# Attention starts after three of nine key pairs, in a transformer layer on eight cores

## The chip, the cores and the metric

One Trainium2 chip, all eight cores. Each core computes one batch element of a transformer-like layer and no core talks to another. The number that counts is the device time of the slowest core, in microseconds, as the median of several executions. A profiled execution gives the rows that are read here. TensorE (PE) does the matmuls and transposes, ScalarE (ACT) the exponentials and other functions, VectorE (DVE) elementwise work and reductions, GpSimd (POOL) some elementwise work and the weight loads, and SyncE (SP) the other loads and stores.

## What is computed

The reference, cut to the parts that matter here. Sizes: `x` is 2048 x 1024 per core, `ctx` 256 x 1024, 16 query heads of 64 on 4 key/value heads.

```python
h_c = modulate(rms_norm(ctx, g_norm_mix), csh_m, csc_m)
kc, vc = jnp.split(h_c @ w_in_l[:, Q_W:V_END], 2, axis=-1)
kc = rms_norm(to_heads(kc, N_KV_HEADS), g_k)
h_x = modulate(rms_norm(x, g_norm_mix), sh_m, sc_m)
qx, kx, vx, fx, glx = split_in_proj(h_x @ w_in_l)
qx = apply_rope(rms_norm(to_heads(qx, N_HEADS), g_q), cos, sin)
kx = apply_rope(rms_norm(to_heads(kx, N_KV_HEADS), g_k), cos, sin)
k_all, v_all = concat(kc, kx), concat(vc, vx)
attn_x = blocked_attention(qx, k_all, v_all)          # softmax over 2304 keys
mix_x = (g_attn * (attn_x @ w_attn_proj) + g_four * (fourier_mix(fx) @ w_fourier_proj)) @ w_o
x = x + gt_m * mix_x
x = x + gt_f * swiglu(modulate(rms_norm(x, g_norm_ffn), sh_f, sc_f), w_gate_up, w_down)
return rms_norm(x, g_final)
```

The shifts, scales and gates (`sh_m`, `sc_m`, ...) come from `silu(c) @ w_ada`, so no key can be made before the four needed blocks of `w_ada` have landed.

## The kernel before

**Front.** `x` and `ctx` are 18 tiles of 128 rows (`NKT`). SP loads them (`load_x`), ACT takes squares and the inverse root (`square_x`, `rstd_x`), DVE scales (`norm_x`), PE transposes (`turn_first`), and DVE copies the result into `hT` (`first_copy`). POOL waits until the x tile numbered `ADA_AFTER` has landed, then issues the loads of four blocks of `w_ada`, of `w_kv` and of the first half of `w_q`; these convert from 32-bit to 16-bit floats on the way. PE turns the four blocks into columns (`ada_cols`, line 439). Then `hT` is modulated in place, in blocks of four tiles: block 0 by DVE (line 924), block 1 by ACT (line 827), blocks 2, 3 and the context by POOL (line 1299).

**Keys.** Nine key pairs follow (`kv(i)`, `NKP` = 9): a pair is two tiles, 16 matmuls for keys and 16 for values. ACT squares the keys (line 833) and copies the values, DVE multiplies by the rotary tables and reduces (`k_heads`, `k_add`, `k_scale`), ACT makes the inverse root (`rstd_k`), PE transposes (`turn_k`, line 467), ACT copies into `kT` (`turned_k`). The first four query groups are mixed in (`q_mm`, `first_heads`, `first_rotate`, `turn_q`).

**Attention.** A loop of 288 batches (`NB`). Batch b issues `qk(2b+2)` (line 503, two matmuls), the value products of earlier steps (`av`, lines 517 and 519), `qk(2b+3)`, and then a filler. ACT does one exponential of 128 x 1024 per step (line 878). The fillers are the rest of the layer's work that needs no attention result yet: query groups (`q`), Fourier inputs (`f`), later `w_ada` columns (`ac`, `ar`), Fourier transforms (`pq`, `pp`) and the gates and projections (`m0` to `m3`, 24 of 32 groups). `plan()` lays them out one after the other, mostly four matmuls per batch, from batch 0 on; `DONE` and `END` tell every engine when each is finished. In the kernel before the fillers end in batch 283, so that the last four batches have none.

**After attention.** The last eight mix groups (`mix_all`, numbers 24 to 31) run on PE alone. Each group needs its `w_mix` block, loaded by POOL (`mix_load`, line 1253) into one of six slots (`MIX_PLACE`): the load waits until the group that used the slot has finished (`s["m1"]`). Block 27 goes into the slot of group 23. The loads of blocks 28 to 31 stand on POOL's queue behind that of `w_o`, which waits for the end of attention. SP starts eight x tile loads at the same time. Then come projection (`project`), the gated feed-forward (`gate_up`) and the down product (line 754).

Of the kernel before, what the change touches and what calls it, by code (L numbers as in the profile page):

```python
# [38 lines left out]
 hrTq kln krs qsq qhw qred qad qhr qln qra qrs moda modg fps fe fs ff ch che gx gxe pq pqe pp ppd px pxd ar arh ard  # L39
# [24 lines left out]
ADA_AFTER = 9  # L64
# [21 lines left out]
def av_steps(b):  # L86
# [14 lines left out]
def plan():  # L101
# [14 lines left out]
    for L in range(24):  # L116
        for part in (0, 2, 3, 1):
            longs.append(("m%d" % part, L, (L // 8 + 1) * 8 * UB + UB))
        for _ in range((2 if L % 3 == 0 else 1) if nq < 28 else 1):
# [3 lines left out]
    size = dict(q=2, f=2, ac=1, ar=2, pq=1, pp=1, m0=2, m1=2, m2=2, m3=1)  # L123
    shorts = []
# [4 lines left out]
    bank = 0  # L129
    cur, left = None, 0  # L130
    for b in range(NB):
        if left == 0:
# [50 lines left out]
def build(debug=False):  # L183
# [150 lines left out]

    def st(a, n=1):
# [40 lines left out]
    def q_turned(i):  # L376
        return (s["hrTe"], NKP + i + 1) if i < 4 else (s["hrTq"], i - 3)
# [26 lines left out]
    def tensor(h):  # L404
# [39 lines left out]
        def kv(i):  # L444
            bk = 3 + 2 * (i % 2)
            if i < 2:
                w.wait_ge(s["mod"], 1)
            elif i < 4:
                w.wait_ge(s["moda"], 1)
            else:  # L450
                w.wait_ge(s["modg"], i // 2 - 1)
            w.wait_ge(s["d_wkv"], 16)
            for kv_, b in enumerate((bk, bk + 1)):
                take(b)
                for a in range(2):
                    ins = group(bank(b)[:, a * 256:a * 256 + 256], 8, lambda k: h_tile(2 * i + a, k),
                                lambda k: Wkv[:, k, kv_ * 256:kv_ * 256 + 256])
                ins.then_inc(s["vps"] if kv_ else s["kps"], 1)
            leave(bk, (s["hsq"], i + 1), (s["hw"], i + 1))
            leave(bk + 1, (s["ve"], i + 1))  # L460
# [22 lines left out]
        def turn_q(i, b):  # L483
# [1066 lines left out]
```

## Time and profile before

| what | us |
|---|---|
| median of three executions | 1403.44 |
| lowest and highest | 1402.55, 1405.42 |
| the profiled execution | 1405.57 |
| its span on the slowest core (core 3) | 1404.0 |
| spans of the eight cores | 1397.0 to 1404.0 |
| PE busy | 1300.0 (93%) |
| ACT busy | 794.2 (57%) |
| DVE busy | 518.7 (37%) |
| POOL busy | 142.9 (10%) |

PE is busy nine tenths of the span or more from the fifth of the forty slices on. The first three slices (105 us) are the front and the beginning of the keys, where PE has 1, 7 and 7 tenths or so and the DMA engines up to nine tenths. So the two places to read closely are the front with the start of attention, and the few gaps that PE has later. Times below are microseconds from the start of the span of core 3 where nothing else is said.

### The profile page before, as it was taken

To read this page: it belongs to the slowest core of one execution; us is meant where nothing else is said; L and a number is where in the kernel's file an instruction comes from. 1 tells how busy PE (TensorE), PEld (TensorE's weight loads), DVE (VectorE), ACT (ScalarE), POOL (GpSimd) and SP (SyncE) were. 2 spreads that over 40 slices of the span, in tenths; PEclk is the share of its full clock that TensorE was granted. 3 is DMA by queue.
4 is the path that set the end of the run, shared out by engine and by line. 5 is a ranking of instruction groups with operands and counts; after the bars stand their busy time and mean duration, and the time that the engine had idled before them with its cause. 6 is when DMAs were issued, how large, how long until landed. Compare 5 with 4: busy or idle time off the path is not lost.

```text
span 1404.0 us, 28178 instructions; the slowest of 8 cores (1397.0 to 1404.0 us)
## 1 busy us (share of the span) xinstructions
PE 1300.0 (93%) x10768; PEld 646.5 (46%) x10768; DVE 518.7 (37%) x867; ACT 794.2 (57%) x988; POOL 142.9 (10%) x211
## 2 busy tenths in 40 slices
PE   3177999999999999999999998999999999999997
PEld 2165455444454544454444443544444444444443
DVE  4178356655334333232211132862211111224443
ACT  5234888878999999999999941771111111111110
POOL 1050111111112021010000000210000000000000
PEclk9998899999999999999999999999999999999999
DMA  8933332420422024223343387771526413022231
GB/s 252 189 66 80 57 71 56 91 58 9 80 33 49 2 54 80 42 40 55 54 91 69 54 147 167 179 244 41 91 41 110 75 31 60 1 91 106 105 120 60
DMA packets 24180, 115.86 MB, mean 83 GB/s; under 512 B 3569, under 2 KB 3698, under 8 KB 20082
## 3 DMA queue, kind: packets, MB, share of 16 engines
q0 software_dynamic: 9072, 65.54, 26.3%
q1 hardware_dynamic: 14978, 48.52, 10.6%
q8 instruction: 89, 1.46, 0.4%
q14 instruction: 41, 0.34, 0.1%
HBM read 162.81 MB, written 16.78 MB: 128 GB/s over the span
## 4 chain that ended last, share of the span: by engine, by line
PE 79%; DMA 9%; DVE 5%; issue 3%; ACT 3%; SPq 1%; POOL 0%; DVEq 0%; ACTq 0%; POOLq 0%
PE PS L418 44%; PE PS L503 12%; PE PS L754 11%; PE PS L519 10%; DMA x_scratch<-SB 3%; DMA SB<-rope_k 3%; DVE SB L919 3%; ACT SB L878 2%; DMA SB<-x 1%; DMA SB<-w_mix 1%; PE PS L517 1%; PE PS L487 1%; PE PS L622 0%; DVE SB L930 0%; DVE SB L927 0%
## 5 line engine op out<-in xcount | busy, mean ns | idle before, releaser
L418 PE MATMUL PS<-SB 128*128 128x512 bf16 (+1 forms) x3328 | 748.0, 374 | 18.9 <-DVE SB L924 9.2
L878 ACT ACTIVATE SB<-PS 128x1024 bf16<-128x1024 f32 x576 | 561.8, 1024 | 72.6 <-PE PS L503 66.8
L418 PEld LDWEIGHTS PS<-SB 128*128 128x128 bf16 x3328 | 304.1, 98 | 380.3 <-issue 89.9
L919 DVE TENSOR_TENSOR SB<-PS,SB 128x512 f32<-128x512 f32 (+2 forms) x294 | 194.2, 676 | 399.6 <-PE PS L418 253.9
L503 PE MATMUL PS<-SB 64*128 64x512 bf16 x1152 | 225.0, 389 | 6.0 <-ACT SB L878 3.5
L909 ACT ACTIVATE SB<-PS 128x512 f32<-128x512 f32 x88 | 52.4, 597 | 241.2 <-PE PS L418 240.1
L519 PE MATMUL PS<-SB 128*128 128x65 bf16 x4608 | 188.0, 194 | 0.4 <-ACT SB L878 0.4
L519 PEld LDWEIGHTS PS<-SB 128*128 128x128 bf16 x4608 | 159.9, 97 | 52.0 <-issue 51.1
L919 DVE TENSOR_TENSOR SB<-SB 128x512 f32<-128x512 f32 (+3 forms) x210 | 143.0, 693 | 43.1 <-POOL SB L1258 23.5
L754 PE MATMUL PS<-SB 128*128 128x512 bf16 x704 | 152.1, 379 | 1.0 <-DVE SB L919 1.0
L927 DVE SCALAR_TENSOR_TENSOR SB<-SB,PS 128x512 f32<-128x512 f32 x64 | 44.0, 687 | 192.0 <-PE PS L418 192.0
L503 PEld LDWEIGHTS PS<-SB 64*128 64x128 bf16 x1152 | 56.2, 93 | 121.6 <-issue 99.6
L754 PEld LDWEIGHTS PS<-SB 128*128 128x128 bf16 x704 | 68.8, 98 | 84.3 <-issue 1.5
L912 ACT ACTIVATE SB<-SB 128x1024 bf16<-128x1024 f32 x16 | 16.9, 1056 | 138.6 <-DVE SB L919 138.6
L930 DVE COPY SB<-PS 128x512 bf16<-128x512 bf16 (+2 forms) x94 | 48.5, 518 | 88.2 <-PE PS L622 41.5
L425 PE MATMUL PS<-SB 128*128 128x128 bf16 x272 | 27.8, 265 | 55.7 <-DVE SB L923 55.0
L1256 POOL TENSOR_SCALAR SB<-SB 128x1 f32<-128x1 f32 (+1 forms) x60 | 22.0, 366 | 500.3 <-DVE SB L993 255.5
L860 ACT ACTIVATE SB<-PS,SB 128x512 f32<-128x512 f32 x64 | 44.1, 689 | 43.5 <-PE PS L418 32.7
L1258 POOL TENSOR_TENSOR SB<-SB 128x1 f32<-128x1 f32 (+1 forms) x60 | 66.4, 1107 | 8.9
L425 PEld LDWEIGHTS PS<-SB 128*128 128x128 bf16 x272 | 22.4, 119 | 63.5 <-issue 60.0
L1253 POOL DMA_DIRECT2D SB<-w_mix x32 | 18.0, 564 | 320.5 <-PE PS L418 320.5
L927 DVE SCALAR_TENSOR_TENSOR SB<-SB 128x1024 f32<-128x1024 f32 (+3 forms) x27 | 26.4, 991 | 41.9 <-POOL SB L1258 39.4
(68 smaller groups left out, 365.5 us busy)
## 6 DMA issues: line engine op xcount, KB each, us to landing
SB<-w_mix POOLq DMA_DIRECT2D x32, 896.0 KB, 8.1
SB<-x SPq DMA_DIRECT2D x32, 512.0 KB, 13.9
SB<-w_ada POOLq DMA_DIRECT2D x12, 1024.0 KB, 8.4
SB<-w_gu POOLq DMA_DIRECT2D x11, 1024.0 KB, 8.0
x_scratch<-SB SPq DMA_DIRECT2D x16, 512.0 KB, 7.3
SB<-x_scratch SPq DMA_DIRECT2D x16, 512.0 KB, 3.3
out<-SB SPq DMA_DIRECT2D x16, 512.0 KB, 2.6
SB<-w_dn POOLq DMA_DIRECT2D x2, 2048.0 KB, 20.6
```

The costliest lines, as they stand in the source:

```text
L418: ins = h.matmul(out, lhsT=lhs(k), rhs=rhs(k), start=k == 0, stop=k == n - 1 and not more)
L425: ins = h.transpose(out=bank_bf(b)[:, k * 128:(k + 1) * 128], in_=xn[:, k * 128:(k + 1) * 128], identity=ident)
L503: ins = h.matmul(bank(b0 + hh), lhsT=kT[hh * 64:(hh + 1) * 64, p, kt * 128:kt * 128 + 128], rhs=qT[hh * 64:(hh + 1) * 64, qb, c, :], start ...
L519: ins = h.matmul(bank(4 + hh)[:, t * 65:t * 65 + 65], lhsT=PT(n)[:, hh * 512 + t * 128:hh * 512 + t * 128 + 128], rhs=V[:, kt, 2 * p + hh, ...
L754: ins = h.matmul(bank(b), lhsT=acts[i][:, t * 128:(t + 1) * 128], rhs=Wds[0][:, i, nb * 512:(nb + 1) * 512] if i < 16 else Wds[1][:, i - 1 ...
L860: h.activation(out=out, in_=bank(b), func=AF.Tanh, scale=0.5, bias=bgate[:, jb:jb + 1]).then_inc(sem, 1)
L878: h.activation(out=PT(n), in_=bank((n % 2) * 2, 2), func=AF.Exp, scale=1.0).then_inc(s["exp"], 1)
L909: h.activation(out=sg[g % 2], in_=bank(b), func=AF.Silu, scale=1.0).then_inc(s["sg"], 1)
L919: return h.tensor_tensor(out=out, in0=a, in1=b, op=op)
L927: return h.scalar_tensor_tensor(out=out, in0=a, scalar=sc, in1=b, op0=op0, op1=op1)
L930: return h.tensor_copy(out=out, in_=in_)
L1258: h.tensor_tensor(out=out, in0=out, in1=mhalf[:, 0:n], op=ALU.pow).then_inc(sem, 1)
```

## The change

Twelve x tiles are loaded and transposed in front, no longer eighteen (`NFIRST`). `ADA_AFTER` goes from 9 to 7. The last six tiles (four of x, two of `ctx`) are loaded once the fourth `w_ada` block has landed; they are normalised and transposed on the way and in the first three batches of attention. Only three key pairs (`NPRE`) and the four query groups come ahead of attention. Pairs 3 to 8 are made one each in batches 0 to 5 (`NJOIN` = 6), which have no filler now; batch b also turns key pair b+1. `plan()` starts at batch 6; to end in batch 287 the last two `m1` pieces (groups 22 and 23) take one batch each, with eight matmuls, not two with four. Value products of batch 2 go to batch 3. Block 1 of `hT` is modulated by POOL, no longer by ACT, and POOL starts only when DVE has finished block 0. The rotary tables are loaded behind x tile 7 and no longer behind all tiles. `mix_load` of block 27 is due in batch 287 at the latest.

```diff
-ADA_AFTER = 9
+NPRE = 3
+NJOIN = NKP - NPRE
+NFIRST = 12
+ADA_AFTER = 7
...
-    elif j == 1:
+    elif j == 1 or b == 2:
         kts = []
+    elif b == 3:
+        kts = [0, 1, 2, 3, 4]
...
+    length = lambda it: 1 if it[:2] in (("m1", 22), ("m1", 23)) else size[it[0]]
...
-    for b in range(NB):
+    for b in range(NJOIN, NB):
...
-        for t in range(NKT):
+        for t in range(NFIRST):
             turn_first(t)
...
+        for i in range(NPRE):
+            keys_values(i, 0)
+            keys_values(i, 1)
+            if i < 2:
+                q_mm(2 * i, 2 * i, 0, 1)
+                q_mm(2 * i + 1, 2 * i + 1, 0, 1)
+        turn_k(0)
         for i in range(4):
-            turn_q(i, (7, 6)[i % 2])
+            turn_q(i, i)
...
         for b in range(NB):
+            if b < NKP - 1:
+                turn_k(b + 1)
+            if b < NJOIN:
+                keys_values(b + NPRE, 0)
+                if b < 3:
+                    turn_first(NFIRST + 2 * b)
+                    turn_first(NFIRST + 2 * b + 1)
+                keys_values(b + NPRE, 1)
             if 2 * b + 2 < NSTEP:
                 qk(2 * b + 2)
...
         for b in range(NB):
+            if b < NKP - 1:
+                turned_k(b + 1)
             for n in (2 * b, 2 * b + 1):
                 w.wait_ge(s["qk"], n + 1)
                 pt_free(w, n)
                 h.activation(out=PT(n), in_=bank((n % 2) * 2, 2), func=AF.Exp, scale=1.0).then_inc(s["exp"], 1)
+                if b < NJOIN:
+                    if n % 2 == 0:
+                        square_k(b + NPRE)
+                    else:
+                        values(b + NPRE)
+                        rstd_k(b + NPRE)
+            if b == 0:
+                norms_x(NKP - 1)
...
         for b in range(NB + 1):
+            if b < NJOIN:
+                k_heads(b + NPRE)
+                k_scale(b + NPRE - 1)
+                k_add(b + NPRE)
+                if b < 3:
+                    first_copy(NFIRST + 2 * b)
+                    first_copy(NFIRST + 2 * b + 1)
+                if b < 2:
+                    norm_x(NFIRST + 2 * b + 2)
+                    norm_x(NFIRST + 2 * b + 3)
...
-            at = max([at] + list(mixes))
+            at = min(max([at] + list(mixes)), NB - 1)
...
+        for t in range(8, NFIRST):
+            load_x(t)
+        w.wait_ge(r["d_ada"][3], 16)
+        for t in range(NFIRST, NKT):
+            load_x(t)
```

How the order of instructions moves, at three places. On PE, from the first key pair into attention (L418 with 128x256 is a key or value product, L418 with 128x512 a query product or filler, L467 the turn of a key pair, L487 that of a query group, L503 a `qk`; two lines of the six that repeat stand):

```order
L418 MATMUL PS<-SB 128x256 x96
L467 MATMUL PS<-SB 128x128 x4
L418 MATMUL PS<-SB 128x256 x32
...
L467 MATMUL PS<-SB 128x128 x12
L487 MATMUL PS<-SB 128x128 x16
L503 MATMUL PS<-SB 128x512 x8
L418 MATMUL PS<-SB 128x512 x4
L503 MATMUL PS<-SB 128x512 x4
```

The same place of the changed kernel, where the same operations have the lines 437, 486, 506 and 523, and 444 is the transpose of an x tile:

```order
L437 MATMUL PS<-SB 128x256 x32
L437 MATMUL PS<-SB 128x512 x16
...
L437 MATMUL PS<-SB 128x256 x32
L486 MATMUL PS<-SB 128x128 x4
L506 MATMUL PS<-SB 128x128 x16
L523 MATMUL PS<-SB 128x512 x4
L486 MATMUL PS<-SB 128x128 x4
L437 MATMUL PS<-SB 128x256 x16
L444 MATMUL PS<-SB 128x128 x16
L437 MATMUL PS<-SB 128x256 x16
L523 MATMUL PS<-SB 128x512 x4
```

Nine pairs stood ahead of the first `qk`; now three do, and the last six rows are the end of the lead-in and batch 0, with a whole pair and two tile transposes between its turn of keys and its `qk` steps.

On ACT, in the changed kernel, from the copies of the turned keys and queries (L790 COPY) to the end of batch 0 (L800 is the square of an x tile, L858 that of a key pair, L918 an exponential, L790 CAST the copy of values, L841 and L843 the inverse root of keys, L808 and L810 that of x); in the kernel before the four copies of `x4` are followed by six exponentials at once:

```order
L790 COPY SB<-PS 128x4x128 x4
L800 ACTIVATE SB<-SB 128x1024 x2
L808 ACTIVATE SB<-SB 128x2
L810 ACTIVATE SB<-SB 128x2
L790 COPY SB<-PS 128x2x256
L918 ACTIVATE SB<-PS 128x1024
L858 ACTIVATE SB<-PS 128x512
L918 ACTIVATE SB<-PS 128x1024
L790 CAST SB<-PS 128x8x64
L841 ACTIVATE SB<-SB 128x8
L843 ACTIVATE SB<-SB 128x8
L800 ACTIVATE SB<-SB 128x1024 x2
```

Two normalisations of two x tiles each have come in, one ahead of the first exponential and one behind batch 0.

On PE, the end of attention before (batches 284 to 287 and the first of the work behind, L519 being `av`):

```order
L503 MATMUL PS<-SB 128x512 x4
L519 MATMUL PS<-SB 128x65 x16
L503 MATMUL PS<-SB 128x512 x4
L519 MATMUL PS<-SB 128x65 x16
L503 MATMUL PS<-SB 128x512 x2
L519 MATMUL PS<-SB 128x65 x40
L418 MATMUL PS<-SB 128x512 x40
```

and in the changed kernel:

```order
L437 MATMUL PS<-SB 128x512 x4
L523 MATMUL PS<-SB 128x512 x2
L539 MATMUL PS<-SB 128x65 x16
L523 MATMUL PS<-SB 128x512 x2
L437 MATMUL PS<-SB 128x512 x4
L539 MATMUL PS<-SB 128x65 x16
L437 MATMUL PS<-SB 128x512 x8
L539 MATMUL PS<-SB 128x65 x24
L437 MATMUL PS<-SB 128x512 x40
```

The four batches without filler are gone, and the last piece of `m1` (`x8`, group 23) stands only 24 `av` matmuls ahead of the end of attention, where 4 batches lay between them.

## Rows read from the trace of the kernel before

**Rows 1.** Span of core 7, and first key matmuls on PE of cores 3 and 7.

```profile
core 7: 1397.0 us, clock 0.989
...
85.61 9.57 PE L418 MATMUL PS<-SB 128*128 128x256 bf16 x60 [9.18 <-DVE SB L924]
...
79.36 12.72 PE L418 MATMUL PS<-SB 128*128 128x256 bf16 x96 [8.50 <-DVE SB L924]
```

**Rows 2.** Timeline 76 to 90 us: start, duration, engine, line, operation, [idle before, releaser].

```profile
76.12 2.76 DVE L927 SCALAR_TENSOR_TENSOR SB<-SB 128x576 f32<-128x576 f32 x4 [2.28 <-DMA SB<-rope_k]
...
80.00 5.25 DVE L924 TENSOR_SCALAR SB<-SB 128x512 bf16<-128x512 bf16 x8
...
89.28 0.60 ACT L833 ACTIVATE SB<-PS 128x512 f32<-128x512 f32 x1 [3.50 <-PE PS L418]
```

**Rows 3.** Timeline: squares of x tiles 9, 13 and 14 on ACT, weight loads on POOL.

```profile
27.90 1.06 ACT L772 ACTIVATE SB<-SB 128x1024 bf16<-128x1024 f32 x1 [0.76 <-DMA SB<-x]
28.43 1.84 POOL L1253 DMA_DIRECT2D SB<-w_ada  x3 [27.74 <-DMA SB<-x]
...
31.05 0.54 POOL L1253 DMA_DIRECT2D SB<-w_ada  x1
...
35.53 1.06 ACT L772 ACTIVATE SB<-SB 128x1024 bf16<-128x1024 f32 x1 [1.59 <-DMA SB<-x]
...
43.56 1.06 ACT L772 ACTIVATE SB<-SB 128x1024 bf16<-128x1024 f32 x1 [6.14 <-DMA SB<-x]
```

**Rows 4.** DMA issues, the fourth `w_ada` block: what, queue, KB, us to landing.

```profile
SB<-w_ada POOLq DMA_DIRECT2D x1, 1024.0 KB, 43.3
```

**Rows 5.** Stretches: busy PE, PEld, DVE, ACT, POOL; granted clock, DMA share, GB/s.

```profile
20.00:25.00 5.00, 0.67 (x7) 0.70 (x8) 1.57 (x3) 4.47 (x9) 0.00 (x0) 1.00 1.01 348
40.00:45.00 5.00, 0.69 (x7) 0.42 (x4) 0.14 (x1) 1.15 (x2) 0.00 (x0) 1.00 1.06 179
132.00:142.00 10.00, 2.77 (x20) 1.83 (x21) 5.87 (x10) 3.56 (x8) 0.53 (x1) 0.52 0.78 161
```

**Rows 6.** Timeline of the key stage: a key pair on PE, two head products on DVE.

```profile
99.17 3.66 PE L418 MATMUL PS<-SB 128*128 128x256 bf16 x32
...
114.10 1.28 DVE L919 TENSOR_TENSOR SB<-PS,SB 128x512 f32<-128x512 f32 x2
```

**Rows 7.** Timeline: the first exponentials, and the first `qk` of batch 6.

```profile
142.72 3.81 ACT L878 ACTIVATE SB<-PS 128x1024 bf16<-128x1024 f32 x4 [1.06 <-PE PS L503]
...
158.98 0.39 PE L503 MATMUL PS<-SB 64*128 64x512 bf16 x2
```

**Rows 8.** Chain, 153 to 156 us: filler, `qk` and `av` of one batch on PE.

```profile
153.75 0.97 PE PS L418 x4
154.71 0.32 PE PS L503 x2
155.04 0.59 PE PS L519 x16
```

**Rows 9.** Timeline of PE, the last four batches and the mix groups behind them.

```profile
813.54 0.39 PE L503 MATMUL PS<-SB 64*128 64x512 bf16 x2 [0.41 <-ACT SB L878]
...
815.37 0.39 PE L503 MATMUL PS<-SB 64*128 64x512 bf16 x2 [0.53 <-ACT SB L878]
...
818.12 0.40 PE L519 MATMUL PS<-SB 128*128 128x65 bf16 x8 [0.37 <-ACT SB L878]
818.43 8.79 PE L418 MATMUL PS<-SB 128*128 128x512 bf16 x40
...
847.39 37.28 PE L418 MATMUL PS<-SB 128*128 128x512 bf16 x160 [4.40 <-DMA SB<-w_mix]
```

**Rows 10.** Timeline of POOL: the load of mix block 27.

```profile
812.43 0.53 POOL L1253 DMA_DIRECT2D SB<-w_mix  x1 [15.36 <-PE PS L418]
```

**Rows 11.** Stretches in and behind the mix groups (first: PE, clock, DMA only).

```profile
824.00:830.00 6.00, 6.00 (x32) 1.00 1.07 180
...
884.00:900.00 16.00, 16.00 (x100) 8.26 (x98) 11.47 (x17) 12.50 (x18) 5.11 (x9) 1.00 0.71 179
```

More of the change, by code:

```diff
@@ L118, in plan @@
             longs.append(("m%d" % part, L, (L // 8 + 1) * 8 * UB + UB))
-        for _ in range((2 if L % 3 == 0 else 1) if nq < 28 else 1):
+        for _ in range((2 if L % 2 == 0 else 1) if nq < 28 else 1):
             if nq < 32:
@@ L442, in ada_cols, with keys_values @@
             leave(b, (s["acd"], i + 1))
[L444 to L449, printed above, removed]
-            else:
[L451 to L460, printed above, removed]
+        def keys_values(i, kv_):
+            if kv_ == 0:
+                if i < 2:
+                    w.wait_ge(s["mod"], 1)
+                else:
+                    w.wait_ge(s["modg"], 1 if i < 4 else 2 if i < 6 else i - 3)
+                w.wait_ge(s["d_wkv"], 16)
+            take(6 + kv_)
+            for a in range(2):
+                ins = group(bank(6 + kv_)[:, a * 256:a * 256 + 256], 8, lambda k: h_tile(2 * i + a, k),
+                            lambda k: Wkv[:, k, kv_ * 256:kv_ * 256 + 256])
+            if kv_ == 0:
+                ins.then_inc(s["kps"], 1)
+                leave(6, (s["hsq"], i + 1), (s["hw"], i + 1))
+            else:
+                ins.then_inc(s["vps"], 1)
+                leave(7, (s["ve"], i + 1))
         def turn_k(i):
@@ L799, in scalar, with norms_x @@
         h.activation(out=scond, in_=cond, func=AF.Silu, scale=1.0).then_inc(s["scond"], 1)
-        for p in range(NKP):
+        def norms_x(p):
             square_x(2 * p)
@@ L803, in scalar @@
             rstd_x(p)
+        for p in range(NFIRST // 2):
+            norms_x(p)
         def rstd_k(i):
@@ L821, in rstd_q, with square_k @@
             h.activation(out=st(c0 + 8, 8), in_=st(c0 + 8, 8), func=AF.Exp, scale=-0.5).then_inc(s["qrs"], 1)
[L823 to L829 removed]
+        def square_k(i):
             w.wait_ge(s["kps"], i + 1)
@@ L1020, in first_copy @@
             w.wait_ge(s["xT"], t + 1)
-            copy(h_out(t), p_k128(t % 3)).then_inc(s["hTd"], 1)
-        for t in range(NKT):
+            copy(h_out(t), p_k128(t % 3 if t < NFIRST else 4 + t % 2)).then_inc(s["hTd"], 1)
+        for t in range(NFIRST):
             norm_x(t)
@@ L1044, in vector @@
             copy(mcol(2 * j + 1), modraw[:, 0, :, j]).then_inc(s["modp"], 1)
-        hT_done(w, 17)
+        hT_done(w, NFIRST - 1)
         modulate(0)
-        q_table(0)
-        w.wait_ge(s["tabq"], 1)
-        for i in range(NKP):
-            k_heads(i)
-            if i:
-                k_scale(i - 1)
-            k_add(i)
-            if i >= 7:
-                first_rotate(i - 7)
-            if i >= 5:
-                first_heads(i - 5)
-        k_scale(8)
+        k_heads(0)
+        k_add(0)
+        first_heads(0)
+        k_scale(0)
+        first_heads(1)
+        first_rotate(0)
+        k_heads(1)
+        k_add(1)
+        first_rotate(1)
+        first_heads(2)
+        k_scale(1)
+        first_heads(3)
         first_rotate(2)
+        k_heads(2)
+        k_add(2)
         first_rotate(3)
+        norm_x(NFIRST)
+        norm_x(NFIRST + 1)
         def fold(fg, piece):
@@ L1377, in sync @@
         h.dma_start(out=cs_t, in_=cs_d).then_inc(s["d_cs"], 16)
-        for t in range(4, NKT):
+        for t in range(4, 8):
             load_x(t)
```

143 lines of the change are left out of this document (80 added, 63 removed).

## The prediction

> **What bounds the kernel now.** I read the spans first, then the chain and timeline of the front, then PE's gaps behind. The cores differ by 7 us, and this difference is there from the first key matmul on: core 3 begins its keys at 85.61 and ends at 1404.0, core 7 at 79.36 and at 1397.0 [rows 1]. What lies behind is 1318.4 and 1317.6 us long, so a microsecond won ahead of the keys is won at the end, if nothing later takes it back. Ahead of the keys core 3 waits for DMA: DVE stands until the rotary table lands at about 75.95, makes its table, then modulates from 80.00 on [rows 2]. The fourth `w_ada` block lands just ahead of that, at 31.05 + 43.3 = 74.35 [rows 3, 4]. Between the end of the keys and attention DVE's query work holds PE back; the granted clock goes to its lower level (0.52 over the stretch, so mostly the 1.2 GHz one) and the first exponential is at 142.72 [rows 5, 7]. From there a batch is PE's: four parts of 0.97, 0.32, 0.59 and 0.32 us, 2.2 in all [rows 8]. Behind attention there is one gap that matters: PE waits 4.40 us for mix block 28 at 847.39 [rows 9], since POOL's queue holds blocks 27, `w_o` and 28 one behind the other.
>
> **Part 1, the front.** POOL's first load waits for x tile 7, not 9. Tile 9 came at 27.90, a tile takes 0.5 MB at 348 GB/s, 1.5 us [rows 3, 5], so the loads start 3 us sooner, near 25.2. From the first issue to the landing of block four are 74.35 - 28.43 = 45.9 us; in them lie five converting loads of 1 MB and 4.5 MB of plain ones (tiles 10 to 17, most of the rotary table). Now the same five meet 2.8 MB (both tables, tiles 8 to 11). 1.7 MB less at 3.0 us/MB saves 5.1: block four at 25.2 + 40.8 = 66.0. Behind it stand the last 32 column matmuls (0.9), three small DVE operations (0.6, since DVE's table work is already done) and the modulation up to the first key matmul, 85.61 - 80.00 = 5.6 [rows 1, 2]: keys start at 73.1, **12.5 us sooner**. Bounds: 10 (the converting loads slow each other as before) to 15 (alone they go faster). The six tiles that left arrive after block four and are not needed for 35 us, so they cost no wait.
>
> **Part 2, keys until batch 6.** Before, from the first key matmul to the first `qk` of batch 6: 158.98 - 85.61 = 73.4 us [rows 1, 7]. After, counted from the first key matmul. Keys of pair 0 take 3.7 us as before (89.28 less 85.61, PE being slow after its idle time), their square 0.6 [rows 2]: DVE starts at 4.4. Its work until the fourth query group is scaled: seven head groups of three operations, 13 additions and scalings, 34 operations at 0.6 (two take 1.28 with the pipe's end, rows 6), 20.4, and 0.7 for four dependent ones: 21.1. It waits 2.2 for the first query product (values of pair 0 and the product stand ahead on PE) and 0.7 behind ACT, which normalises x tiles 12 and 13 (2 x 1.06 and small ones, 2.9) before it squares pair 2. That gives 28.4; turn and copy of the last query group take 0.6 each and their hand-overs 0.4, so `qk` starts at 30.0, and the first two take 1.2 at the slow clock. ACT then normalises two more tiles and copies keys: first exponential at 33.4, against 142.72 - 85.61 = 57.1. But each of the six joined batches now holds a whole pair, 3.66 us of PE [rows 6], and a hand-over from PE to ACT (0.6) to DVE (heads 1.8, scale 0.6) and back to PE's next turn, 5.1 with the keys' half pair (1.8) and the turn. By batch: 8.4 (PE still slow: keys 3.5, two tile transposes 2.0, values 1.9, turn and `qk` 1.0), 8.3 (ACT's next normalisation, 2.9, stands ahead of the key copy that frees bank 7), 6.7 (DVE's tile copies ahead of the scaling), 6.6 (five `av` steps), 5.1, 5.1; sum 40.2. `qk` of batch 6 waits 0.9 for its key copy and that of batch 8 for 0.6: 30.0 + 1.2 + 40.2 + 1.5 = 72.9 against 73.4, **0.5 us sooner**. Bounds: PE alone needs 34.7 for the six batches (six times 3.66 + 0.4 + 0.64, transposes 3.6, nine `av` steps 2.9), which is 5.5 less; above, a hand-over that is 1 us longer in each batch and a lead-in longer by 3 is 9 more.
>
> **Part 3, the fillers.** Six of them, 5.7 us of PE, leave batches 0 to 5 and come back at the end: four fill the empty last batches, two make `m1` of groups 22 and 23 twice as long. Of those 5.7 the idle time of the empty batches, 0.41 + 0.53 + 0.37 = 1.3 [rows 9], takes some: **4.4 us later**. This is PE at its own pace, so the bounds are near, 4 to 5.7.
>
> **Part 4, mix block 27.** Its load waits for the last piece of group 23's `m1`. That was in batch 283 and the issue at 812.43, 6.0 us ahead of the end of attention at 818.43 [rows 9, 10]. Now the piece lies 0.8 us (24 `av` matmuls) ahead of the end, so the issue comes about 0.3 ahead of it. Its user, group 27, comes 18 us behind the end, later than the load. But the DMA engines are fully busy from then on (share 1.07 [rows 11]), and `w_o` and block 28 stand behind it on the same queue: PE's wait for block 28 grows from 4.4 by at least the 5.7 us that the load is later. Beside the eight x tiles that SP starts at that moment, block 27 takes 0.92 MB at some 120 GB/s (two thirds of the 180 [rows 11], as in the front, where a tile of 0.5 MB and a block of 1 MB share 8 us), 7.6 us, where it had the engines to itself for 6; so up to 8. I take **6.3 us later**. All of it passes: the projection behind has PE full [rows 11].
>
> The sum: -12.5 - 0.5 + 4.4 + 6.3 = -2.3. The profiled execution took 1405.57 (span 1404.0 and 1.6 around it), 2.1 above the median; it goes to 1403.3, and the median from 1403.44 to **1401.1**.
>
> The 10.7 us of parts 3 and 4 I hold for the surest, the 13 of parts 1 and 2 for the least sure.
>
> **Rivals.** (a) The joined batches run at PE's own pace, ACT and DVE hidden: 5.5 less, 1395.6. For it: DVE is 37% busy over all; against it: in batches 0 to 2 DVE has 6 us of work itself, and ACT three extra normalisations. (b) Block 27 costs nothing because its lateness is hidden: 1394.8. Against it stands the gap that is there already. (c) *Slower:* x tile 11, not block four, ends the front. After its landing come square, scaling, transpose and copies (6 us), DVE's tables (3.5) and columns (1.1), 10.6 before modulation. While the converting loads run a plain tile comes every 8 us (tile 13 at 35.53, tile 14 at 43.56 [rows 3]), and tile 11 has the tables and three tiles ahead of it. It decides from 66.0 + 1.5 - 10.6 = 57 on. After POOL's first issue at 28.43 four tiles still came within 7 us, by which tile 11 lands near 48. If the slow rate held from the start it would land with block four at 66 and keys start 9 us later than I say: 1410. (d) *Slower:* the hand-over chain is longer than I counted, the 9 us of part 2's bound: 1410. (e) PE stays at 1.2 GHz through the joined batches, because it pauses at every hand-over. A pair then takes 6.8 us, and the batches 20 more in all: 1421. Against it: the low level stands in the rows behind a stretch in which PE only did single turns and waited [rows 5], and the joined batches give it whole pairs; a slower PE would also have fewer pauses.
>
> The Trainium skill speaks for (e): TensorE: Matmul & The Clock Gate, on the second failure mode of the clock gate, tells of a kernel that cycled through PSUM banks with small pauses between groups of matmuls, where the clock went back and forth. By that page the sum would be that of (e), by the rows mine; no row of this trace has pauses of that kind with a whole pair between them.
>
> **How the numbers follow.** My forecast 1401.1 has 0.45, with 1397 to 1405 as its own range; (a) 0.15, (b) 0.07, (c) 0.08, (d) 0.20, (e) 0.05. A measurement can tell about 0.2%, 2.8 us, from no change: faster is under 1400.6, slower over 1406.2. Faster: (a), (b) and 0.18 of the forecast, 0.40. Slower: (c), (e), half of (d), and 0.02, 0.25. Same: 0.35. The range runs from 1395, which takes in (a), to 1410, which takes in most of (d).
>
> **What would show it.** Right: first key matmul of core 3 near 73 and preceded by DVE's modulation and that by the fourth `w_ada` block; first exponential near 107; first `qk` of batch 6 near 146; attention ends near 810 with no pause in its last batches; a wait for mix block 28 of 10 to 12 us in place of 4.4. Wrong: keys at 80 or later, behind an x tile (c); joined batches with PE nearly full, `qk` of batch 6 before 142 (a) or a low clock over several of them (e); a wait for block 28 of 6 us or less (b).

## The result, and the profile after

| | before | after |
|---|---|---|
| median, us | 1403.52 (4 runs, 1402.55 to 1405.42) | 1413.86 (4 runs; of the three the ratio uses, 1413.29) |
| ratio | | 1.0068, 95% interval 1.0049 to 1.0088 |
| profiled execution, us | 1405.57, span 1404.0 (core 3) | 1413.29, span 1411.3 (core 5) |

The change makes the kernel 0.7% slower; the forecast was 1401.1, the range 1395 to 1410. Here and below the ratios leave out executions in which the cores of a die stay behind at a lower clock, while the medians take in all, which puts them up to 0.7 us higher.

The runs below were taken on more than one chip, each with runs of the kernel before beside it. A ratio is to those, so ratios are the safer thing to compare; by them 0.001 is 1.4 us.

The cores of the changed kernel are 9 us apart. Spans and granted clocks of its cores:

```profile
core 3: 1405.5 us, clock 0.987
core 4: 1402.2 us, clock 0.987
core 5: 1411.3 us, clock 0.983
```

The front is where the change promised most, and it gave more than I counted: the first key matmul comes 19.0 us sooner on core 3, and 16.5 in the mean of the cores (83.0 before, 66.5 after). Timeline of core 3 (start, duration, engine, line, operation, [idle before, releaser]); the lines answer to [rows 1 to 4]:

```profile
20.78 2.44 POOL L1319 DMA_DIRECT2D SB<-w_ada  x3 [20.10 <-DMA SB<-x]
...
36.08 1.06 ACT L800 ACTIVATE SB<-SB 128x1024 bf16<-128x1024 f32 x1 [8.33 <-DMA SB<-x]
44.60 1.06 ACT L800 ACTIVATE SB<-SB 128x1024 bf16<-128x1024 f32 x1 [7.37 <-DMA SB<-x]
...
61.84 0.99 PE L457 MATMUL PS<-SB 128*128 128x2 bf16 x32 [9.43 <-DMA SB<-w_ada]
63.56 2.67 DVE L972 TENSOR_SCALAR SB<-SB 128x512 bf16<-128x512 bf16 x8
66.60 2.72 PE L437 MATMUL PS<-SB 128*128 128x256 bf16 x12 [3.77 <-DVE SB L972]
```

The first key matmul starts at 66.60, not 85.61, and the last thing ahead of it is indeed the fourth `w_ada` block, then the modulation. From there I followed the kernel by the exponentials, two of which belong to each batch: counted off in the trace of one core, they are a clock that runs through all of attention. Times between marks on core 5 (the slowest after) and core 3 (the slowest before), in us; "batch n" is its first exponential:

| stretch | core 5: before, after | change | core 3: change |
|---|---|---|---|
| start to first key matmul | 83.1, 65.8 | -17.3 | -19.0 |
| to batch 6 | 71.4, 73.3 | +1.9 | +1.5 |
| to batch 10 | 9.4, 13.3 | +3.9 | +2.5 |
| to batch 20 | 22.8, 23.5 | +0.7 | +0.7 |
| to batch 26 | 16.0, 20.8 | +4.8 | +2.6 |
| to batch 36 | 24.2, 24.1 | -0.1 | -0.1 |
| to batch 42 | 14.7, 19.3 | +4.6 | +2.0 |
| to the last exponential | 572.6, 577.9 | +5.3 | +5.4 |
| to the end | 588.4, 593.3 | +4.9 | +5.9 |
| sum | 1402.6, 1411.3 | +8.7 | +1.5 |

Four places take back what the front gave: batches 6 to 10, 20 to 26, 36 to 42, and from there to the mix groups and through them. PE's timeline on core 5 shows the first three as waits:

```profile
140.27 0.61 PE L523 MATMUL PS<-SB 64*128 64x512 bf16 x2 [1.75 <-ACT SB L918]
...
145.95 0.39 PE L523 MATMUL PS<-SB 64*128 64x512 bf16 x2 [1.75 <-ACT SB L918]
...
180.92 0.98 PE L457 MATMUL PS<-SB 128*128 128x2 bf16 x32 [4.80 <-DMA SB<-w_ada]
...
229.74 0.37 PE L537 MATMUL PS<-SB 128*128 128x260 bf16 x1 [2.70 <-DVE SB L967]
```

The first two (batches 6 and 7) are `qk`, waiting for ScalarE, which first copies the turned key pair. The third is a late `w_ada` column product (`ac` 1, planned for batch 19). It reads a block whose load POOL could issue only when `ac` 0 of batch 16 had been done: three batches, 7 us, for a load that takes longer. On core 5 the late `w_ada` loads land 7.9 to 10.3 us after their issue; this one was issued at 171.04 and let PE go on at 180.92. The fourth is the first `av` of batch 38, waiting for VectorE to read out the sums of unit 3. What VectorE does just then:

```profile
223.46 1.29 DVE L967 TENSOR_TENSOR SB<-PS,SB 128x512 f32<-128x512 f32 x2 [3.17 <-ACT SB L824]
224.67 0.68 DVE L1041 TENSOR_REDUCE SB<-SB 128x8 f32<-128x512 f32 x1
225.26 2.42 DVE L967 TENSOR_TENSOR SB<-SB 128x1023 f32<-128x1023 f32 x3
...
227.67 0.68 DVE L975 SCALAR_TENSOR_TENSOR SB<-SB 128x512 f32<-128x512 f32 x1
228.59 0.21 DVE L1221 RECIPROCAL SB<-PS 128x8 f32<-128x8 f32 x1 [0.24 <-DVE SB L975]
```

The query heads of group 8 and a fold piece of the Fourier part (2.42 us) stand ahead of the reciprocal. The units of attention are nine batches long and stay where they were; the fillers moved by six. So a filler's VectorE work now meets the end of a unit where it had not before.

Such a wait can cost more than its length, since the clock may fall with it. Stretches of core 5 (the last line is of core 3): busy PE, granted clock, DMA share, GB/s:

```profile
178.00:182.00 4.00, 1.08 (x34) 0.89 0.42 86
182.00:186.00 4.00, 4.00 (x33) 0.50 0.37 51
186.00:190.00 4.00, 4.00 (x34) 0.76 1.00 197
...
226.00:230.00 4.00, 1.30 (x9) 0.86 0.00 0
230.00:234.00 4.00, 4.00 (x34) 0.50 0.00 0
234.00:238.00 4.00, 4.00 (x47) 0.78 0.00 0
...
226.00:238.00 12.00, 11.13 (x138) 1.00 0.39 67
```

At either wait the granted clock goes to the lower of its two levels, 1.2 GHz, for some 7 us (0.86, 0.50 and 0.78 over three stretches of 4 us make 6.9). On core 3 it stayed at 1.00 from 226 to 238, so there the same wait of 2.70 us cost 2.0 in all; on core 5 it cost 4.6. The other cores had this wait of 2.70 too: batches 36 to 42 took 16.7 us on cores 3, 4, 6 and 7, 18.1 or 18.2 on cores 0, 1 and 2, and 19.3 on core 5. The Trainium skill, TensorE: Matmul & The Clock Gate, HAM oscillation, tells that a wait for DMA between matmuls can put the next ones on the low clock; the 4.80 us that core 5 waits for `w_ada` agree.

The fourth place is the end of attention and the mix groups. On core 5 the mix groups begin at 821.44; in the kernel before they began at 815.69 on that core. PE's wait for block 28 is 8.63 there, and 6.25 on core 3, where it was 6.02 and 4.40 [rows 9]. Core 5:

```profile
818.99 1.89 PE L437 MATMUL PS<-SB 128*128 128x512 bf16 x8
820.72 0.89 PE L539 MATMUL PS<-SB 128*128 128x65 bf16 x24
821.44 4.91 PE L437 MATMUL PS<-SB 128*128 128x512 bf16 x22
...
854.63 15.71 PE L437 MATMUL PS<-SB 128*128 128x512 bf16 x59 [8.63 <-DMA SB<-w_mix]
```

### The profile page after: what moved, and what is told of

Its sections match the earlier page's. It is cut to its first block, busy times and chain, and to the rows that moved or that the text cites. A ratio compares the mean times of both kernels' runs of the same rounds, so it can differ in the third digit from the quotient of the medians.

```text
span 1411.3 us, 28188 instructions; the slowest of 8 cores (1402.2 to 1411.3 us)
## 1 busy us (share of the span) xinstructions
PE 1303.4 (92%) x10768; PEld 648.0 (46%) x10768; DVE 516.4 (37%) x867; ACT 788.2 (56%) x980; POOL 155.3 (11%) x227
## 3 DMA queue, kind: packets, MB, share of 16 engines
q0 software_dynamic: 9072, 65.54, 26.0%
q1 hardware_dynamic: 14978, 48.52, 10.2%
HBM read 162.81 MB, written 16.78 MB: 127 GB/s over the span
## 4 chain that ended last, share of the span: by engine, by line
PE 78%; DMA 8%; DVE 5%; ACT 4%; issue 3%; SPq 1%; POOL 0%; DVEq 0%; ACTq 0%; POOLq 0%
PE PS L437 44%; PE PS L523 11%; PE PS L779 11%; PE PS L539 10%; DMA SB<-w_ada 3%; DVE SB L967 3%; ACT SB L918 3%; DMA x_scratch<-SB 2%; DMA SB<-w_mix 1%; DMA SB<-x 1%; PE PS L537 1%; PE PS L642 1%; PE PS L506 0%; DVE SB L978 0%; ACT SB L824 0%
## 5 line engine op out<-in xcount | busy, mean ns | idle before, releaser
L437 PE MATMUL PS<-SB 128*128 128x512 bf16 (+1 forms) x3328 | 749.4, 374 | 19.6 <-DMA SB<-w_mix 8.6
L918 ACT ACTIVATE SB<-PS 128x1024 bf16<-128x1024 f32 x576 | 562.7, 1024 | 82.2 <-PE PS L523 74.8
L967 DVE TENSOR_TENSOR SB<-PS,SB 128x512 f32<-128x512 f32 (+3 forms) x294 | 194.4, 676 | 417.4 <-PE PS L437 253.4
L779 PEld LDWEIGHTS PS<-SB 128*128 128x128 bf16 x704 | 68.8, 98 | 84.3 <-issue 1.5
L444 PE MATMUL PS<-SB 128*128 128x128 bf16 x272 | 25.4, 251 | 39.7 <-DVE SB L971 39.1
L444 PEld LDWEIGHTS PS<-SB 128*128 128x128 bf16 x272 | 20.8, 113 | 47.0 <-issue 43.3
## 6 DMA issues: line engine op xcount, KB each, us to landing
SB<-w_dn POOLq DMA_DIRECT2D x2, 2048.0 KB, 19.3
```

The source lines that it names most:

```text
L437: ins = h.matmul(out, lhsT=lhs(k), rhs=rhs(k), start=k == 0, stop=k == n - 1 and not more)
L444: ins = h.transpose(out=bank_bf(b)[:, k * 128:(k + 1) * 128], in_=xn[:, k * 128:(k + 1) * 128], identity=ident)
L779: ins = h.matmul(bank(b), lhsT=acts[i][:, t * 128:(t + 1) * 128], rhs=Wds[0][:, i, nb * 512:(nb + 1) * 512] if i < 16 else Wds[1][:, i - 1 ...
L918: h.activation(out=PT(n), in_=bank((n % 2) * 2, 2), func=AF.Exp, scale=1.0).then_inc(s["exp"], 1)
L967: return h.tensor_tensor(out=out, in0=a, in1=b, op=op)
```

## Experiments

My theory after the traces: the joined stage itself is not what makes it slower. The new plan is: its order of two `w_ada` products, its meeting with the end of unit 3, the fillers at the end. The rival: the joined stage leaves engines late, and the waits come from that.

**One filler earlier (a_ada).**

```diff
-            longs += [("q", 4), f[0], ("q", 5), f[1], f[2], late.pop(0), f[3], late.pop(0)]
+            longs += [("q", 4), f[0], ("q", 5), f[1], late.pop(0), f[2], f[3], late.pop(0)]
```

> The changed kernel, with one filler of its plan moved: the first late column product of w_ada (ac 0) stands two batches earlier (batch 14 in place of 16), so that the load which its end releases has five batches ahead of its user in batch 19, not three; every other filler ends in the same batch as before, but one piece of the Fourier input. Theory A: the wait of PE for w_ada in batch 19 to 20 (3.1 to 5.3 us by core) is caused by that distance alone, and the low clock behind it goes with it. Then the wait is gone and the time falls by 4 to 6 us, to 1408 (ratio to the kernel before 1.003). Rival: the time is given back at the next stall of the vector engine, in batch 38, and the total falls by less than 2 us, 1412 (1.006).

Measured: 1408.18, ratio 1.0016 (1.0005 to 1.0027): by the medians 5.7 us less than the changed kernel, by the ratios 7, where I expected 4 to 6. The wait is 0 to 1.1 us by core. On core 5 it is 1.10, and batches 20 to 26 take 15.8 us where they took 20.8:

```profile
179.46 0.95 PE L457 MATMUL PS<-SB 128*128 128x2 bf16 x32 [1.10 <-DMA SB<-w_ada]
```

The theory holds. On cores 0, 4, 6 and 7, where the wait is gone, the stretch takes 13.4 us; with waits of 3.4 to 5.3 it took 18.8 to 21.1. So a wait cost 1.4 to 2.4 us beyond its length. More than half of the distance to the kernel before was the place of one filler of 1 us.

**The reading of the sums ahead of the query heads (b_read).**

```diff
                 if kind == "q":
+                    if b == 36:
+                        read_values(3)
                     q_heads(i, bk, hu_q, hw_q, hsq_q)
...
-            if b % UB == 0 and b:
+            if b % UB == 0 and b and b != 36:
```

> The changed kernel, with the vector engine's reading of the attention sums of unit 3 put ahead of the query heads and the fold piece that fall into the same batch 36 (one batch only). Theory B: PE's wait of 2.70 us for the first av of batch 38 comes from about 5 us of vector work that the new plan puts ahead of that reading, and the low clock for some 8 us behind it belongs to it. Then that wait is gone, and the time falls by 2 to 4.5 us, to about 1410 (1.005). Rival: the same work, now behind the reading, holds up PE two batches later by as much (a filler whose bank it frees), and the time stays at 1413.5 (1.007).

Measured: 1414.93, ratio 1.0066 (1.0044 to 1.0088), as the changed kernel. The rival was right. The `av` no longer waits, but the transpose of unit 3's results behind it does (L642, still in batch 38), on every core, for a copy that stands behind the same work. Core 5:

```profile
232.34 0.38 PE L642 MATMUL PS<-SB 128*128 128x128 bf16 x4 [2.56 <-DVE SB L978]
```

So the order in which VectorE does this work is not the cause. What is left is that so much of it falls into three batches; best1 below tests that.

**The plan alone (before_plan).** The kernel before, with this out of the change:

```diff
+        if fg == 0:
+            longs += [("q", 4), f[0], ("q", 5), f[1], f[2], late.pop(0), f[3], late.pop(0)]
...
-        for _ in range((2 if L % 3 == 0 else 1) if nq < 28 else 1):
+        for _ in range((2 if L % 2 == 0 else 1) if nq < 28 else 1):
...
-    for b in range(NB):
+    for b in range(6, NB):
```

and the short `m1` pieces of groups 22 and 23, with the due time of block 27.

> The kernel before, with the filler plan of the changed one alone: no filler in batches 0 to 5, the same fillers from 6 on, m1 of groups 22 and 23 in one batch each, the order of the late w_ada products, the load of mix block 27 in the last batch. Keys are still made ahead of attention. Theory P (plan): four losses belong to the plan, not to the joined stage: fillers 5.4, the later mix block with what lies behind attention 5, w_ada 4.8 with its clock, the vector engine's queue in batch 36 4.6; less about 1 us that six batches without filler save beyond their filler. Sum 19: 1422 us (1.0135). Rival: the stalls in batches 19 and 38 come from the joined stage (late key work, x tiles, the clock it leaves), and then only 9 us are lost: 1412 (1.0065).

Measured: 1419.28, ratio 1.0093 (1.0072 to 1.0115). By the ratio 13 us are lost, by the medians 16: between the 19 of the theory and the 9 of the rival, so the total alone decides nothing. The traces do. With keys made ahead of attention, as before, both waits are there on every core, in the same batches, 3.2 to 4.6 us and 2.70. Core 5:

```profile
188.52 0.99 PE L443 MATMUL PS<-SB 128*128 128x2 bf16 x32 [3.63 <-DMA SB<-w_ada]
...
236.61 0.27 PE L521 MATMUL PS<-SB 128*128 128x260 bf16 x1 [2.70 <-DVE SB L923]
```

They belong to the plan, as theory P says, though its sum was 3 to 6 us too high. Of that, 2.7 are known: the six batches without filler save 3.7 us on core 5 (first key matmul to batch 10: 77.1, was 80.8), and I had allowed 1. Against this kernel the changed one is 5.4 us faster by the medians and 3.5 by the ratios, whose intervals overlap: that is all that front and joined stage bring together. Core 5 begins its keys 18.2 us sooner (65.8 against 84.1) and then takes 86.6 us to batch 10 where this kernel takes 77.1, so more than half of the front is spent again by batch 10.

**w_o in two halves (tail_wo).**

```diff
-        load_k(Wo, wo_d, s["d_wo"], 8)
+        wo = wo_d.rearrange("p (k n) -> p k n", k=8)
+        h.dma_start(out=Wo[:, 0:4, :], in_=wo[:, 0:4, :]).then_inc(s["d_wo"], 16)
         for L in range(28, 32):
             mix_load(L)
+        h.dma_start(out=Wo[:, 4:8, :], in_=wo[:, 4:8, :]).then_inc(s["d_wo"], 16)
```

> The changed kernel, with the load of w_o in two halves: the first where it was, the second behind mix block 31. Theory T: PE's wait for mix block 28 (6.3 to 8.6 us) is time in which the block stands behind the 2 MB of w_o; with half of it gone from the queue block 28 lands 6 us or more sooner, and since the projection starts some 35 us later, nobody waits for the second half. The wait falls to under 3 us and the time by 5 to 7, to 1407 (1.0025). Rival: block 29 to 31 wait in its place, or the projection waits for the second half, and the total changes by less than 2 us, 1413 (1.007).

Measured: 1411.24, ratio 1.0041 (1.0024 to 1.0058): 2.6 us less by the medians, 3.8 by the ratios, where I expected 5 to 7. The wait fell to 3.9 to 5.3 us by core. With the short waits for the blocks behind, the mean of the cores is 4.4, 3.6 less than in the changed kernel (8.0), and not 6. Two cores now wait 0.5 and 0.9 us for `w_o`; otherwise nothing came in its place. Core 5:

```profile
849.25 21.00 PE L437 MATMUL PS<-SB 128*128 128x512 bf16 x84 [3.96 <-DMA SB<-w_mix]
```

**The same in the kernel before (before_wo).**

> The kernel before, with the load of w_o in two halves, the second behind mix block 31. In the changed kernel that took the wait for block 28 from 7 to 9 down to 4 to 5. Here the wait is 4.4 to 6.5 and block 27 is 6 us earlier: it falls to 0 to 2, and the time by 3 to 5, to 1400 (0.997). Rival: with the wait gone the loads behind (29 to 31, x tiles) are late in its place, and it stays within 1 us: 1403 (0.9995).

Measured: 1405.33, ratio 0.9995 (0.9985 to 1.0006): no change, the rival's figure. But not for the rival's reason: the wait for block 28 is still there, 3.8 to 5.1 us (4.54 on core 3 against 4.40 before; with the blocks behind, the mean of the cores is 4.5, where it was 5.3). So in the kernel before, `w_o` was little of what block 28 waited for; something else keeps it near 4, in both kernels.

**Block 27 earlier (tail_dbl).**

```diff
-    length = lambda it: 1 if it[:2] in (("m1", 22), ("m1", 23)) else size[it[0]]
+    length = lambda it: 1 if it[0] in ("m0", "m2", "m1") and it[1] in (22, 23) else size[it[0]]
```

> The changed kernel with six mix pieces of groups 22 and 23 (m0, m2, m1 of both) in one batch each in place of two: the last piece of group 23's m1 ends in batch 283 as in the kernel before, and batches 284 to 287 have no filler. Theory: the load of block 27 is then issued some 6 us ahead of the end of attention as before, and PE's wait for block 28 falls from 7 to 9 us back to 4.4 to 6.5; the empty batches cost 1.0 to 1.3 of idle time. Together 1.5 to 3 us faster: 1411.5 (1.0055). Rival (part 4 of the forecast as it was priced, 6.3 us): 5 us faster, 1408.5 (1.0035). Another: double fillers hold back the exponentials, and it is slower than the changed kernel.

Measured: 1411.71, ratio 1.0047 (1.003 to 1.0064): 2.2 us less by the medians, 3 by the ratios, as the theory has it. The load of block 27 is issued 6.6 us ahead of `w_o`'s, and the wait falls to 4.1 to 5.7. Core 5:

```profile
817.46 0.53 POOL L1319 DMA_DIRECT2D SB<-w_mix  x1 [10.87 <-PE PS L437]
824.10 0.53 POOL L1319 DMA_DIRECT2D SB<-w_o  x1 [6.11 <-PE PS L539]
...
852.53 9.82 PE L437 MATMUL PS<-SB 128*128 128x512 bf16 x33 [4.51 <-DMA SB<-w_mix]
```

With the blocks behind, the mean of the cores is 3.1 less than in the changed kernel, and from the start of the mix groups to the end they take 3.1 less too. So much the late block cost, where the forecast had 6.3.

**The start of the converting loads alone (before_ada7).** `ADA_AFTER = 7` in the kernel before.

> The kernel before, with the first w_ada load waiting for x tile 7 in place of 9. If the start of the converting loads sets the end of the front, keys begin 3 us sooner (cores 76 to 83) and the time falls to 1400.5 (0.998). If it is the amount of data that all loads carry ahead of the keys, the x tiles and the rotary table come later by as much, and nothing changes: 1403.5 (1.000). The changed kernel began its keys 17 us sooner; what this run doesn't give of them belongs to the six x tiles that left the front, and to what they kept waiting.

Measured: 1415.17, ratio 1.0064 (1.0049 to 1.008). Neither expectation: keys begin at 88.4 to 92.3, some 7 to 8 us *later*. Timeline of core 3:

```profile
24.49 2.51 POOL L1253 DMA_DIRECT2D SB<-w_ada  x3 [23.80 <-DMA SB<-x]
...
78.89 0.75 DVE L923 TENSOR_SCALAR SB<-SB 128x1024 bf16<-128x1024 f32 x1 [10.49 <-ACT SB L782]
...
92.26 3.15 PE L418 MATMUL PS<-SB 128*128 128x256 bf16 x14 [6.81 <-DVE SB L924]
```

The loads start 3.9 us sooner (24.49 against 28.43), and then the tiles of `x` and `ctx` are what comes last: of those still on their way when the converting loads start, nearly each takes some 8 us (on core 3 their squares start at 39.72, 47.44, 56.29, 63.79 and 71.87), and two more of them do. This is rival (c) of the prediction, in the other kernel.

**All mended (best1).** The changed kernel with a_ada's and tail_wo's edits and two more: two fold pieces one batch later, out of batch 36, and in batches 6 and 7 the filler piece ahead of `qk`.

```diff
+        folds = {b + (fp[0] == 1 and fp[1] > 0): fp for b, fp in folds.items()}
...
+            early = NJOIN <= b < NKP - 1
+            if early:
+                for kind, i, part, nparts, bk in SLOTS[b]:
+                    fill(kind, i, part, nparts, bk)
             if 2 * b + 2 < NSTEP:
                 qk(2 * b + 2)
```

> The changed kernel with four edits: the ac filler two batches earlier (as in a_ada), the fold pieces of Fourier group 1 that fell into batches 36 and 37 one batch later, in batches 6 and 7 the filler piece between the turn of a key pair and the qk that waits for its copy, and the load of w_o in two halves (as in tail_wo). Theory: PE's wait of 2.70 us in batch 38 is vector work of 5 us where 2.4 of it is the fold piece: gone to under 0.5. The two waits of 1.75 us in batches 6 and 7 are the path turn, copy, exponential on ScalarE with nothing else for PE: each falls by the 1.0 us of a filler piece, to 0.8. w_o gives 2.7 as measured. With 5 for the ac filler: 1413.3 - 5 - 3.5 - 2.5 - 2.7 = 1399.6 (ratio 0.997). Rival: as with the reading put first, each wait comes back some batches later, and it stays at the sum of what was measured, 1413.9 - 5.5 - 2.7 = 1405.7 (1.001).

Measured: 1399.38, ratio 0.9957 (0.9942 to 0.9972): faster than both. The median is 0.2 us from what I expected, the ratio lower than the expected 0.997. On core 5:

```profile
143.15 0.39 PE L523 MATMUL PS<-SB 64*128 64x512 bf16 x2 [0.77 <-ACT SB L923]
146.53 0.39 PE L523 MATMUL PS<-SB 64*128 64x512 bf16 x2 [0.89 <-ACT SB L923]
...
220.06 0.27 PE L537 MATMUL PS<-SB 128*128 128x260 bf16 x1 [0.30 <-DVE SB L972]
223.05 0.38 PE L642 MATMUL PS<-SB 128*128 128x128 bf16 x4 [0.59 <-DVE SB L983]
```

The stretch from batch 36 to 42 takes 15.0 us (19.3 in the changed kernel, 14.7 before), from batch 6 to 10 it takes 10.7 (13.3 and 9.4). The four edits were not timed one by one here; two of them were above, and what the other two gave is read from these waits and stretches and not from a time.

**x tiles held back (best_hold).** best1, and on SyncE's queue, where it reloads x behind attention:

```diff
+                if t == 3:
+                    w.wait_ge(r["d_wm"][MIX_PLACE[28]], 16 * (mix_turn(28)[0] + 1))
                 h.dma_start(out=x8[t % 8], in_=x_d[t * 128:(t + 1) * 128, :]).then_inc(r["d_x"][t % 8], 16)
```

> best1 with one more wait: the queue of SyncE reloads three x tiles behind attention and holds the other five back until mix block 28 has landed. Theory: what is left of PE's wait for block 28 (4.3 to 5.6 us), in this kernel as in the kernel before with w_o in two halves, is the x tiles that share the DMA engines with it: with five fewer (2.5 MB) it falls under 1.5 and the time by 3 to 4, to 1396 (ratio 0.9935). Rival: blocks 29 to 31, half of w_o and the x tiles then meet later and the projection waits for one of them: same as best1, 1399.4 (0.9957), or slower.

Measured: 1396.04, ratio 0.9933 (0.9905 to 0.9962). The x tiles were most of what still kept block 28: PE waits 0.8 to 2.6 us for it by core, where it was 4.3 to 5.6 in best1 (on core 3 2.61 and 4.63). Part comes back where the projection waits for the second half of `w_o`. The time is the expected one, but the intervals of this ratio and of best1's overlap, so the gain in time is likely and not shown. Waits of PE there, core 3 (who, for whom: us in all, times, longest):

```profile
PE PS L437 <- DMA SB<-w_o: 3.1, 1, 3.1
PE PS L437 <- DMA SB<-w_mix: 2.6, 1, 2.6
```

**The converting loads two tiles sooner, or later (best_ada5, best_ada9).** best1 with `ADA_AFTER` 5 and 9.

> best1 with POOL's first converting load waiting for x tile 5 in place of 7. In the changed kernel the front ends with the fourth w_ada block (61.7 on core 3, first key matmul 66.6), and x tile 11 lands at 44.5. If that block stays the end, keys begin about 2.7 us sooner (tile 5 lands 2.7 ahead of tile 7) and the time falls to 1396.7 (0.9938). Rival, the one of the forecast named (c): every x tile that meets converting loads takes some 8 us; six of them (6 to 11) then land at 20 + 6 x 8 = 68, later than the block, and keys begin at 75 or later: 1408 (1.0015). The kernel before with its loads moved from tile 9 to 7 lost 8 us this way.

Measured: 1404.88, ratio 1.0007 (0.9993 to 1.002). Rival (c) on four cores of eight: on cores 1, 3, 4 and 6 keys begin at 72.8 to 75.2, on the others at 65.8 to 67.7. Core 3, the square of x tile 11, and the keys:

```profile
59.05 1.06 ACT L805 ACTIVATE SB<-SB 128x1024 bf16<-128x1024 f32 x1 [7.50 <-DMA SB<-x]
...
72.84 20.40 PE L437 MATMUL PS<-SB 128*128 128x256 bf16 x128 [3.92 <-DVE SB L977]
```

> best1 with POOL's first converting load waiting for x tile 9 in place of 7, so that the six tiles fewer in front stand alone. Theory: the five converting loads take the same 41 us from their first issue, which comes when tile 9 lands, 5 us later than tile 7 (25.5 against 20.2): keys begin 4 to 5 us later, 71, and the time is 1404 (0.9985). Rival: with tiles 8 and 9 out of the way the converting loads meet 1 MB less and take 3 us less, and only 2 are lost: 1401.5 (0.997).

Measured: one time of use, 1400.04, too few for a ratio. Keys begin at 66.9 to 69.2, where they begin at 64.4 to 68.8 in best1. The loads start 5.1 us later than in the changed kernel and the fourth block is there 0.3 us later:

```profile
25.88 1.84 POOL L1325 DMA_DIRECT2D SB<-w_ada  x3 [25.20 <-DMA SB<-x]
...
62.16 0.99 PE L457 MATMUL PS<-SB 128*128 128x2 bf16 x32 [11.24 <-DMA SB<-w_ada]
66.91 19.81 PE L437 MATMUL PS<-SB 128*128 128x256 bf16 x128 [3.76 <-DVE SB L977]
```

The rival's direction, and further: no more than 1 or 2 us of the front are `ADA_AFTER`'s. The rest of its gain came with the six tiles that left it, the rotary tables that moved ahead, and the 2.6 us of the modulation; no run takes the first two apart.

## Why the prediction was wrong

**The step that failed** is in part 3. It lets the moved fillers cost their own time on PE and nothing else ("This is PE at its own pace, so the bounds are near, 4 to 5.7"). In the new plan one of them releases its load too late, and others pile up VectorE's work. That makes two waits, in batches 19 and 38, that with their clock cost 9.4 us on core 5 and for which the sum has no term. The other parts, one by one:

**Part 1 (-12.5, bounds -10 to -15): too small.** Core 3 gained 19.0. The transfer was right: 40.8 us forecast from the first issue to the fourth block, about 41 measured (20.78 to 61.84). Two terms of the sum were mis-sized. The issue was put at 25.2 and came at 20.78: tile 7 landed near 20, and not 3 us ahead of the row of tile 9 [rows 3]. That row is from the core whose front was the slowest; in the kernel before the square of tile 7 starts between 18.9 and 24.3 by core, latest on core 3. Why its tiles came sooner in the run of the changed kernel is not shown, so that part of the gain was luck. And the modulation took 2.67 us, not 5.25 [rows 2], as POOL and ScalarE no longer modulate beside it. The second stood in the diff, in the new wait of POOL for DVE's block.

**Part 2 (-0.5): the chain mostly right, one term too small.** The first `qk` starts 31.7 us behind the first key matmul on core 5 and 32.5 on core 3 (forecast 30.0), the six joined batches take 39.7 on core 5 (98.47 to 138.14; forecast 40.2), and single ones are within 1 us. The `qk` of batch 6 comes 74.4 us behind the first key matmul on both cores (forecast 72.9). The first turns of the batches on core 5:

```profile
98.47 0.61 PE L486 MATMUL PS<-SB 128*128 128x128 bf16 x4
...
106.12 0.38 PE L486 MATMUL PS<-SB 128*128 128x128 bf16 x4 [0.33 <-ACT SB L790]
...
114.04 0.38 PE L486 MATMUL PS<-SB 128*128 128x128 bf16 x4 [1.46 <-DVE SB L967]
...
120.34 0.38 PE L486 MATMUL PS<-SB 128*128 128x128 bf16 x4 [0.28 <-ACT SB L790]
...
126.49 0.40 PE L486 MATMUL PS<-SB 128*128 128x128 bf16 x4
```

The term that failed is the last: "`qk` of batch 6 waits 0.9 for its key copy and that of batch 8 for 0.6". In batches 6 and 7 nothing of PE stands between the turn of a key pair and the `qk` behind it. The way is turn, copy (0.6), the exponential that frees the bank (1.0), `qk`: 1.75 each time. With the low clock that comes with them, batches 6 to 10 cost 3.9 more than before on core 5. best1 put the filler into that hole and had 2.7 of it back on core 5, 2.6 on core 3.

**Part 3 (+4.4): apart from the two waits, the size off too.** Six fillers cost 5.7 of PE, and I let the idle time of the empty batches take 1.3. From batch 42 to the start of the mix groups core 5 takes 574.1 before and 581.3 after, 7.2 more: the idle time at the end is gone, but new waits for VectorE come with the fillers' new places, for instance this one of batch 148, on core 5:

```profile
500.63 1.02 PE L437 MATMUL PS<-SB 128*128 128x512 bf16 x4 [0.75 <-DVE SB L978]
```

PE's waits between 240 and 815 sum to 8.7 before and 10.3 after: 5.7 and 1.6 make about the 7.2.

**Part 4 (+6.3, bounds 5.7 to 8): too large.** The wait for block 28 grew by 1.9 on core 3 and 2.6 on core 5, and tail_dbl puts the price of the late block at 3.1. The failed step is "w_o and block 28 stand behind it on the same queue": block 28 did not wait for its turn only. It cannot be issued before the mix group whose slot it takes is done, 15 us behind `w_o`; and best_hold shows that the x tiles share the engines with it from there on. Neither moves with block 27.

**What is missing from the sum** made the difference between the same and slower. The two waits of batches 19 and 38 are 9.4 us on core 5 (4.6 on core 3); without them core 5 would be 0.7 us sooner than before, not 8.7 later. Both could be read in the plan: two `ac` products that stood seven batches apart now stand three apart, with a load in between that takes 8 to 10 us, about four batches; and a query group now ends in the last batch ahead of the reading of a unit's sums, with a fold piece beside it. I had counted the fillers that moved, and not asked of each what load or what VectorE work it releases and when.

**The rivals.** (a), joined batches at PE's pace: no, they took 39.7. (b), block 27 for nothing: no, 3.1. (c) did not come in this kernel, tile 11 lands at 44; two tiles further it did. (d), a longer chain: with (c) its time, 1410, is nearest, but not its mechanism. (e), 1.2 GHz through the joined batches: no, their time is that of the forecast; the low level came with single waits of 2.7 and 4.8 us instead. Cores 3 and 5 end 5.8 us apart; 4.0 of this arise from batch 6 to 10 and from 36 to 42 (1.4 and 2.6), where both wait equally long, so that part is the clock.

## What to carry to other kernels

When a planned list of fillers is shifted against a loop with a period of its own, go through the list: for each filler that releases a load, the batches to its user; for each that gives another engine work, what that engine must do in the same batches. Here the fillers' own time was 5.7 of the 19.6 us that core 5 lost in batches 20 to 26, 36 to 42 and from there to the end. And when a front waits for several kinds of loads at once, ask what data must have arrived, not when the last load is issued: with six tiles fewer, the tables ahead and VectorE alone at its modulation the keys began some 15 us sooner, while an earlier issue gave 1 or 2 us, or took 7 (best_ada5) or 9 (before_ada7).

## What the hardware showed that I had not expected

A 1 MB block of the converting loads has twice its size read. Over the changed kernel the converting queue wrote 65.54 MB and the other 48.52. The first is read as 32-bit floats, so twice over, and of the second 16.78 MB are writes to HBM; 131.1 and 31.7 make 162.8 MB, what the profile gives as read:

```profile
q0 software_dynamic: 9072, 65.54, 26.0%
q1 hardware_dynamic: 14978, 48.52, 10.2%
...
HBM read 162.81 MB, written 16.78 MB: 127 GB/s over the span
```

So the fall from 348 to 179 GB/s in [rows 5] is for the larger part the same traffic, counted where it is written. While both queues are busy about one x tile lands for each block: tiles 10 and 11 at about 36.1 and 44.6 (the ACT rows above), 8.5 us apart, and five blocks in 41 us, 8.2 each. Read, a tile and a block are some 2.6 MB, an estimate of 310 GB/s from these two numbers. The Trainium skill, DMA: Bandwidth & Descriptors, Queues, rings and completion order, says that each DMA engine takes packets in turn from the queues that have work; one tile for one block agrees with it.

The same eight bf16 scalings take VectorE 5.25 us with POOL and ScalarE at the same work, and 2.67 without; which of the two holds it up no run takes apart. And a PE wait of 2.7 us brought the low clock on cores 0, 1, 2 and 5 and not on the other four, all with the same program and with this wait ending within 5 us of each other; what decides between them these runs don't show.
